# Norm weight rows and gate biases of a two-layer streaming trunk: one row loaded per use and spread by GpSimd, in place of broadcasting DMAs

### What does this kernel compute?

```python
h = h + 0.5 * _rmsnorm(_swiglu(_rmsnorm(h, g[0]), f1g, f1u, f1d), g[1])
m = _mixer(_rmsnorm(h, g[2]), ...)     # pool, window attention, gated conv
h = h + _rmsnorm(m, g[3])
h = h + 0.5 * _rmsnorm(_swiglu(_rmsnorm(h, g[4]), f2g, f2u, f2d), g[5])
# inside the mixer:
gates = sigmoid(gl.reshape(bsz, n, 3, D_MODEL) + b_gate.reshape(3, D_MODEL))
merged = (gates[:, :, 0] * (y_pool @ w_branch[:a0])
          + gates[:, :, 1] * (y_att @ w_branch[a0:a1])
          + gates[:, :, 2] * (y_conv @ w_branch[a1:]))
```

### What was edited?

Each use of a post-norm row now begins with two DMAs of 2 KB each into rows 64 and 96 of `sc`, which are otherwise unused, and two GpSimd partition broadcasts of 512 columns each into `g_row`. A layer's gate bias is brought by six DMAs of 2 KB into unused rows of `hh` and `b_halo`, and spread into `sig` by six partition broadcasts. The small DMAs are issued one use ahead. The bias is spread after the seam ahead of the mixer, behind the post-norm row of that mixer's own seam.

```diff
@@ -221,6 +222,9 @@
 
         X_BANKS, XH_BANK = (6, 7, 2, 3), (4, 3)
 
+        g_at = [sc[r:r + 1, :] for r in (64, 96)]
+        bias_at = [t[r:r + 1, at:at + BANK] for t, r, at in
+                   ((hh, 64, 0), (hh, 64, BANK), (hh, 96, 0), (hh, 96, BANK), (b_halo, 64, 0), (b_halo, 96, 0))]
         PAIRS = KD // 2
         CONSTS, CACHED, COPIES = 16, 3, 5
 
@@ -264,8 +268,27 @@
                     copies[0] += 1
                     return copies[0]
 
+                def gain_rows(p):
+
+                    for n, at in enumerate(g_at):
+                        pool.dma_start(at, g_post[p:p + 1, n * BANK:(n + 1) * BANK]).then_inc(g_rows_in, 16)
+
                 def gain(p):
-                    pool.dma_start(g_row[:, :], g_post[p].partition_broadcast(P)).then_inc(g_in, 16)
+                    pool.wait_ge(g_rows_in, 16 * 2 * (p + 1))
+                    for n, at in enumerate(g_at):
+                        pool.partition_broadcast(g_row[:, n * BANK:(n + 1) * BANK], at).then_inc(g_spread, 1)
+                        pool.wait_ge(g_spread, 2 * p + n + 1)
+
+                def bias_rows(m):
+
+                    for n, at in enumerate(bias_at):
+                        pool.dma_start(at, b_gate[m:m + 1, n * BANK:(n + 1) * BANK]).then_inc(bias_rows_in, 16)
+
+                def bias(m):
+                    pool.wait_ge(bias_rows_in, 16 * NGATE * (m + 1))
+                    for n, at in enumerate(bias_at):
+                        pool.partition_broadcast(sig[:, n * BANK:(n + 1) * BANK], at).then_inc(bias_spread, 1)
+                        pool.wait_ge(bias_spread, NGATE * m + n + 1)
 
                 def cached(m):
                     for u in range(NKV):
@@ -280,7 +303,8 @@
                     pool.wait_ge(rest_zeroed, u + 1)
 
                 pool.wait_ge(chunk_used, 2)
-                gain(0)
+                gain_rows(0)
+                bias_rows(0)
 
                 keys = mask_in.rearrange("(g i) c -> g i c", g=GROUPS)[:, 0, :]
                 for u in range(NKV):
@@ -310,20 +334,21 @@
                                      ident[at, at].unsqueeze(1).unsqueeze(3).broadcast_to([GROUPS, NG, GROUPS, GT])).then_inc(consts_made, 1)
                     pool.wait_ge(consts_made, pool_copies())
                 cached(0)
+                gain(0)
+                gain_rows(1)
 
                 pool.dma_start(o_cache, cache_rows).then_inc(stored, 16)
                 for p in range(SEAMS):
                     m = p // 3
                     if PHASES[p] == "mix":
 
+                        bias(m)
+                        if m + 1 < DEPTH:
+                            bias_rows(m + 1)
                         pool.wait_ge(kvp_made, m + 1)
                         pool.dma_start(o_kvp[m], kvp[:, :]).then_inc(stored, 16)
                         pool.wait_ge(e_made, m + 1)
                         pool.dma_start(o_e[m], e_main[:, :]).then_inc(stored, 16)
-                    elif p % 3 == 0:
-
-                        pool.wait_ge(chunk_used, PHASE0[p + 1])
-                        pool.dma_start(sig[:, :], b_gate[m].partition_broadcast(P)).then_inc(bias_in, 16)
 
                     if p + 1 < SEAMS:
                         if p == 1:
@@ -334,6 +359,8 @@
                         if p == 0:
                             pool.wait_ge(hh_ready, 1)
                         gain(p + 1)
+                        if p + 2 < SEAMS:
+                            gain_rows(p + 2)
                 pool.wait_ge(stored, 16 * (1 + 2 * DEPTH))
 
             @block.tensor
@@ -1052,7 +1079,7 @@
                     ffn = PHASES[p] == "ffn"
                     b = 0 if ffn else 4
                     los(c_end + SEAM_LO[PHASES[p]])
-                    dve.wait_ge(g_in, 16 * (p + 1))
+                    dve.wait_ge(g_spread, 2 * (p + 1))
                     for half in range(2):
                         cols = slice(half * BANK, (half + 1) * BANK)
 
@@ -1179,7 +1206,7 @@
                                                  ).then_inc(gate_made, 1)
 
                     los(c0 + C_GATE + 1 + AHEAD)
-                    dve.wait_ge(bias_in, 16 * (m + 1))
+                    dve.wait_ge(bias_spread, NGATE * (m + 1))
                     gate(0)
 
                     for t in range(2):
```

More of the change, by code:

```diff
@@ L185, in trunk_kernel @@
         y_low, y_sum, yh_root, hh_ready = sem("y_low"), sem("y_sum"), sem("yh_root"), sem("hh_ready")
-        g_in = sem("g_in")
+        g_spread = sem("g_spread")
         silu_done, mid_made, mid_turned, midt_hi_made, midt_lo_made = (
@@ L204, in trunk_kernel @@
             sem(n) for n in ("sig_done", "merged_made", "merged_turned", "mg_hi_made", "mg_lo_made"))
-        cached_in, bias_in, stored, y_stored = sem("cached_in"), sem("bias_in"), sem("stored"), sem("y_stored")
+        cached_in, bias_spread, stored, y_stored = sem("cached_in"), sem("bias_spread"), sem("stored"), sem("y_stored")
+        g_rows_in, bias_rows_in = sem("g_rows_in"), sem("bias_rows_in")
         dve_step = sem("dve_step")
```

### What does the profiler show before the change?

How to read it: one execution, slowest core, us unless ns; L and a number is a source line. 1 busy time by engine, 2 the same in 40 slices (tenths; PEclk the granted TensorE clock), 3 DMA queues, 4 the chain that set the end, 5 groups by cost and what they waited for, 6 DMA issues and landing times.

```text
span 697.9 us, 8444 instructions; the slowest of 8 cores (695.7 to 698.1 us)
## 1 busy us (share of the span) xinstructions
PE 674.2 (97%) x3395; PEld 543.4 (78%) x3395; DVE 545.0 (78%) x466; ACT 479.5 (69%) x493; POOL 25.3 (4%) x49
## 2 busy tenths in 40 slices
PE   7999999999999999999999999997988999999996
PEld 5888889887777777788888788885865777788885
DVE  4677667544797669999898799877667689999984
ACT  5965555344776486897777887666666696887762
POOL 1303000000000000000000000000000000000000
PEclk9999999999999999999999999999899999999999
DMA  8999998666599869999999999999999999999960
GB/s 249 357 298 313 317 334 281 227 234 217 159 302 315 268 216 271 322 323 335 342 338 332 315 332 338 335 339 330 320 336 320 339 331 319 293 339 342 334 210 30
DMA packets 30118, 206.81 MB, mean 296 GB/s; under 512 B 3792, under 2 KB 3952, under 8 KB 6000
## 3 DMA queue, kind: packets, MB, share of 16 engines
q1 hardware_dynamic: 27584, 196.46, 84.4%
q0 software_dynamic: 2496, 9.82, 5.3%
HBM read 204.95 MB, written 1.54 MB: 296 GB/s over the span
## 4 chain that ended last, share of the span: by engine, by line
PE 79%; DMA 9%; DVE 7%; issue 2%; ACT 1%; SPq 0%; DVEq 0%
PE ps L359 41%; PE ps L365 20%; PE ps L374 10%; DMA raw<-weights 8%; DVE w_lo L1007 3%; PE ps L440 1%; DMA hh<-x_halo 1%; PE ps L611 1%; PE ps L409 1%; PE ps L609 1%; PE ps L383 1%; DVE y_gain L1062 1%; PE ps L644 1%; ACT w_hi L749 1%; PE ps L659 1%
## 5 line engine op out<-in xcount | busy, mean ns | idle before, releaser
L1007 DVE TENSOR_TENSOR w_lo<-raw,w_hi 128x2048 fp32r<-128x2048 f32 x186 | 421.9, 2290 | 86.0 <-ACT w_hi L749 85.6
L749 ACT CAST w_hi<-raw 128x2048 fp32r<-128x2048 f32 x186 | 352.1, 1913 | 108.2 <-PE ps L365 39.4
L359 PE MATMUL ps<-w_hi,x_hi 128*128 128x512 f32 (+1 forms) x576 | 216.8, 392 | 0.5 <-ACT w_hi L749 0.5
L359 PE MATMUL ps<-w_hi,x_lo 128*128 128x512 f32 (+1 forms) x576 | 209.1, 379 | 0.0
L365 PE MATMUL ps<-w_lo,x_hi 128*128 128x512 f32 (+1 forms) x576 | 146.0, 378 | 0.8 <-DVE w_lo L1007 0.8
L359 PEld LDWEIGHTS ps<-w_hi,x_hi 128*128 128x128 f32 x576 | 109.5, 191 | 20.3 <-issue 1.5
L359 PEld LDWEIGHTS ps<-w_hi,x_lo 128*128 128x128 f32 x576 | 110.1, 191 | 18.0
L365 PEld LDWEIGHTS ps<-w_lo,x_hi 128*128 128x128 f32 x576 | 102.5, 189 | 21.4 <-DVE w_lo L1007 2.0
L359 PE MATMUL ps<-w_hi,midt_hi 128*128 128x512 f32 x176 | 69.8, 397 | 0.0
L359 PE MATMUL ps<-w_hi,midt_lo_t 128*128 128x512 f32 x176 | 69.5, 395 | 0.0
L365 PE MATMUL ps<-w_lo,midt_hi 128*128 128x512 f32 x176 | 48.0, 394 | 0.0
(11 more groups left out here) (192 smaller groups left out, 511.9 us busy)
## 6 DMA issues: line engine op xcount, KB each, us to landing
raw<-weights SPq DMA_DIRECT2D x186, 1024.0 KB, 14.8
g_row<-g_post POOLq DMA_DIRECT2D x6, 512.0 KB, 10.6
sig<-b_gate POOLq DMA_DIRECT2D x2, 1536.0 KB, 13.0
h<-x_main SPq DMA_DIRECT2D x1, 512.0 KB, 4.5
att<-k_ext POOLq DMA_DIRECT2D x4, 128.0 KB, 6.6
vx<-v_ext POOLq DMA_DIRECT2D x2, 256.0 KB, 9.2
o_kvp<-kvp POOLq DMA_DIRECT2D x2, 256.0 KB, 6.7
o_y<-h SPq DMA_DIRECT2D x2, 256.0 KB, 2.1
```

The costliest lines, as they stand in the source:

```text
L359: pe.matmul(out, xs(part, k), column(hi, c, k, cols), start=first and part == 0, stop=False)
L749: act.copy(w_hi[c % NHI][:, 0:n], raw[c % NR][:, 0:n]).then_inc(hi_made, 1)
L1007: dve.tensor_tensor(w_lo[c % NR][:, 0:n], raw[c % NR][:, 0:n], w_hi[c % NHI][:, 0:n].bitcast(F32), ALU.subtract).then_inc(lo_made, 1)
```

### How long did it take before?

| what | value |
|---|---|
| time, median of 3 runs (range) | 703.86 us (703.77 to 704.47) |
| the profiled execution's own time, and span of its slowest cores | 700.5 us, 697.9 to 698.1 us |
| TensorE matmul busy, VectorE, ScalarE, GpSimd | 97%, 78%, 69%, 4% |
| read from HBM | 204.95 MB, 296 GB/s over the span |
| chain that ended last, by engine | PE 79%, DMA 9%, DVE 7%, issue 2% |
| `sig` broadcasts issued at | 174.9 and 485.2 us |
| `g_row` broadcasts, first and last issued at | 26.8 and 598.6 us |
| halo's use of `g_row` (first seam), first gate's use of `sig` | 181.1 us, 219.6 us |
| GpSimd's two clearings of 64 x 1216 fp32 at the start | 1.84 us together |
| low part of a chunk on VectorE (raw and high part both in SBUF) | 2290 ns, 186 times |

### Faster or slower?

The edit saved 1.6% of the run time.

The changed kernel takes 691.9 us (median of 691.71, 691.86 and 694.33), against 703.82 us for the kernel before on the same chip: a ratio of 0.9841 with a 95% interval of 0.9820 to 0.9862, or 11.2 us less (9.7 to 12.7). The ratio weighs all three times, and they average 692.6 us. One execution beside these, with one die at a lower clock, is left out of the comparison. The profiled execution took 694.3 us, and its slowest core spans 692.5 us, against 700.5 and 698.1 us before.

The account below looks back on a forecast made before the run. TensorE sets the pace nearly everywhere, and transfers cost time only where weights come late. From 9.4 us of DMA time and at most 10.6 us recoverable, it took about 6 us, predicting 697.8 us, range 692 to 705.

Parts of the forecast that it names:

- Direction, place and separation: Three rows and the second bias, between about 290 and 515 us, count; other broadcasts give nothing; chance of faster 0.64.
- The ceiling: From 479 to 520 us: 6.65 us of idle TensorE plus 3.9 us from two clocks, 10.6 us at most.
- The DMA time per byte: Three rows and the second bias, 3.1 MB at 330 to 340 GB/s, are 9.4 us of DMA time.
- the discount: Start of the second layer's mixer: about 6 us taken, from 9.4 us of DMA time and 10.6 us at most.
- The first ground: The second bias falls into the 479 to 520 us stretch itself and helps only what comes after; no separate size.
- The second ground: At the seam of the second layer's mixer, other waits stay; no separate size.
- The new work: 24 partition broadcasts on an idle GpSimd, 1 to 2 us each; up to some 4 us each harmless for the gate.
- The feared way to slower: Before the gate, eight 3 us broadcasts hold up VectorE's subtractions: 24 us against 12 us slack, near 710 us; slower 0.22.

### Why was the prediction right, and where its size was off?

**The main cause is the DMA time that the broadcasts took from the weights, in the one stretch in which weights come late.** The changed kernel takes 11.2 us less (ratio 0.9841). From about 290 us of the span on, the DMA engines are full (share 0.99 to 1.00 on core 7) and bring weights more slowly than TensorE uses them, so buffers filled earlier are used up at about 479 us; DMA time spent on something else from 290 us until the shortage ends at about 545 us then delays the weights. In the kernel before, the chain of work that ended last goes through the weights' DMA for 36 us from 479 us on. With half of the broadcast bytes put back outside that stretch the kernel took 692.1 us (ratio 0.9832, against 0.9841 for the change itself). With a quarter put back inside it, the second layer's bias, it took 696.7 us, and with another quarter, three post-norm rows, 697.6 us: 4.5 and 5.4 us of the gain lost, each good to about 2 us.

**Direction, place and separation held.** The forecast was that only four of the eight broadcasts count (the three rows issued at about 290, 390 and 490 us, and the second layer's bias) and that the others give nothing, since they meet full buffers. In the traces the two sub-layers in question are 1.7 and 6.0 us shorter as the median of the cores; the others agree within 0.3 us.

**The ceiling was set too low.** The forecast took TensorE's idle time of 6.65 us and 3.9 us of lost clock from 479 to 520 us on core 7, and held that no more than 10.6 us could be gained. It left out the next 25 us, in which TensorE was busy but at a granted clock of 0.92: 2.0 us more, 12.6 us in all. In the same stretches core 7 of the changed kernel still has 1.95 us idle and about 0.08 x 19 = 1.5 us of lost clock, so 9.1 us of the 12.6 were recovered on that core. Core 7 is the longest core of that trace. The same sum from 479 to 545 us is 8.9 to 14.4 us over the 8 cores before, with a median of 11.2 us, and has a median of 3.7 us after. That is 7.5 us recovered, as in the seam times; the rest of the timed 11.2 us is not in this pair of executions, which lie only 6.2 us apart.

**The DMA time per byte was too small.** The forecast priced the 3.1 MB at the rate of the whole stream, 330 to 340 GB/s, and got 9.4 us. But the packets on GpSimd's queue took 16 engines' time for 5.3% of 697.9 us = 37.0 us before, and 1.7% of 692.5 us = 11.8 us after: 25.2 us for 6.24 MB, or 4.0 us per MB. The weights' queue took 84.4% of 697.9 us for 196.46 MB, or 3.0 us per MB. Put back by themselves, the bias took about 5 us of this time and the three rows about 7 us, together 12 us where the forecast had 9.4 us. The times lost, 4.5 and 5.4 us, are too rough to tell 9.4 from 12 us. Part of the higher price is probably the repeated row: with each broadcast replaced by a transfer of the same size that reads 128 different rows, the kernel before ran 3.7 us faster (ratio 0.9947, 0.9928 to 0.9965), while with one row of the weights read 128 times, on another chip, it was no faster (ratio 0.9994).

**The step that failed was the last one, the discount.** From 9.4 us of DMA time and a ceiling of 10.6 us the forecast took about 6 us, on the ground that the second bias falls into the late stretch and helps only what comes after it, and that other waits of the seam would stay. The first ground is true and takes nothing off: put back alone, that bias cost 4.5 us, all of it after the fourth seam, because the shortage goes on behind it. With the bias back, core 7's TensorE idled for 4.55 us from 500 to 545 us, and in the changed kernel not at all. The two groups together cost 9.9 us for about 12 us of DMA time. So a transfer cost most of its DMA time, wherever in the stretch it fell, where the forecast allowed 6 of 9.4 us. The second ground is half true: of the 4.01 us of waiting at the seam, 1.95 us stayed on core 7. The result lies at the low edge of the range of 692 to 705 us: the median is 691.9 us, and the ratio gives 692.7 us.

**The new work was as cheap as hoped.** A partition broadcast of 512 columns takes 0.80 us alone; the forecast had 1 to 2 us. The feared way to slower, a broadcast that holds up VectorE's subtraction for its whole length, is real in kind and small in size. GpSimd and VectorE on core 2 of the changed kernel:

```profile
496.47 5.25 POOL L290 PARTITION_BROADCAST sig<-hh  x4
501.81 5.25 POOL L290 PARTITION_BROADCAST sig<-b_halo  x2
```
```profile
498.70 10.36 DVE L1034 TENSOR_TENSOR w_lo<-raw,w_hi 128x2048 fp32r<-128x2048 f32 x4 [1.98 <-ACT w_hi L776]
...
523.39 0.75 DVE L1205 SCALAR_TENSOR_TENSOR sig<-ps,stat,sig 128x512 f32<-128x512 f32 x1
```

The four subtractions beside broadcasts take 2.59 us each where 2.29 us is usual, and the two last broadcasts 2.6 us each where 0.80 us is usual. So it is mostly GpSimd that waits, 1.8 us at a time, and VectorE loses 0.3 us per subtraction. Over the whole execution the mean subtraction went from 2290 to 2300 ns (slowest core of each kernel). The bias is complete at 507.1 us and first used at 523.4 us. With every broadcast done twice the ratio was 0.9856 on another chip, no different from 0.9841 within the intervals. The Trainium skill (SBUF — State Buffer, section "Who interferes with whom") has a VectorE instruction with two SBUF inputs contend with a GpSimd one that reads SBUF. The trace agrees that they do: 2.58 us against 0.80 us on GpSimd.

### What carries over to other kernels?

Find the stretch first in which DMA is short: in this kernel 3.1 MB of broadcasts were worth 10 to 11 us when issued between 290 and 490 us, and nothing measurable outside. Count a side transfer there at most of its DMA time, even when it falls in the middle of the shortage. Its own queue's time (share of the engines times the span) can be higher per byte than that of the main stream, here 4.0 against 3.0 us per MB. The ceiling of such a gain is idle time plus what the lower clock costs, also in the busy stretch behind it, and it is better taken as the median of the cores than from one core.

### What did the runs show of the hardware that was not expected?

- A DMA that reads one HBM row for all 128 partitions seems to take longer than one of the same size from 128 rows: the packets on GpSimd's queue took 5.0 to 5.4% of the engines' span against 4.4 to 4.8%, and the kernel ran at 0.9947 of its time with distinct rows. With one row of the same tensor it ran at 0.9994, but on another chip and with a queue share, 4.5 to 5.3%, that overlaps with both. The rows here are 4 and 12 KB; how it depends on that was not tried.
- Of a GpSimd partition broadcast and a VectorE subtraction of two SBUF tensors that run together, GpSimd's loses far more: 0.80 us becomes 2.58 us, and 2.29 us becomes 2.59 us. A broadcast can take longer still: the longest in the changed kernel was 4.90 us, on core 2, begun at 185.15 us beside two subtractions back to back. Back-to-back subtractions alone do not explain it, since the broadcasts at 501.8 and 504.5 us, beside such subtractions too, took 2.58 us. What does stays open.

```profile
184.91 4.48 DVE L1034 TENSOR_TENSOR w_lo<-raw,w_hi 128x2048 fp32r<-128x2048 f32 x2
```
```profile
185.15 4.90 POOL L279 PARTITION_BROADCAST g_row<-sc  x1 [107.04 <-DVE hh L1106]
```
